# A decoder layer with an expert FFN on one core: where the expert search and its first dot products stand

## What was changed

Twelve of the first half's sixteen search items move to VectorE beside that half's query projection, where their queries stay in SBUF; the other four stand ahead of the second half's heads, with their scores beside the transposes. The heads take 24 dots each and the mix 12 per step, so that two blocks (256 dots) are done before the expert stage, for one. The expert stage opens with block 2's dots: 32 before the first pass, 16 and 36 in its halves, and the other 44 in the first half of the second pass.

```diff
+FIRST_DOTS = (32, 48, 84)
...
-E_GROUPS = SLOTS // E_ROWS
-E_MID, E_OUT, E_PQ = 8, 8, 8
-G_OUT = E_MID * (D // P) // E_ROWS
+E_SETS = 3
+E_BLOCKS = 2
+E_HEAD, E_MID, E_OUT, E_PQ = 24, 12, 8, 8
+G_MID = E_HEAD * NH // E_ROWS
+G_OUT = G_MID + E_MID * (D // P) // E_ROWS
 G_PQ = G_OUT + E_OUT * (D // P // 2) // E_ROWS
+E_GROUPS = G_PQ + E_PQ * (PH // 2) // E_ROWS
+S_MID, S_OUT, S_PQ = SLOTS, SLOTS + E_MID * (D // P), E_HEAD * NH
+assert S_OUT + E_OUT * (D // P // 2) == 2 * SLOTS and S_PQ + E_PQ * (PH // 2) == SLOTS
+TAIL_Q = PH // 2 - 1
...
-            return SLOTS * (n - 1) + k
+            return SLOTS * (n - E_BLOCKS) + k
+
+        def raised(n):
+
+            return n - E_BLOCKS + 1
...
-            if n == 1:
-                done = -(-SLOTS * 3 // 4 * (at_tile + 1) // DOT_TILES) + SLOTS // 4
+            if n == E_BLOCKS:
+                if at_tile < -HALF_T:
+                    done = FIRST_DOTS[0] + -(-(FIRST_DOTS[1] - FIRST_DOTS[0]) * (at_tile + NTILE + 1) // HALF_T)
+                elif at_tile < 0:
+                    done = FIRST_DOTS[1] + -(-(FIRST_DOTS[2] - FIRST_DOTS[1]) * (at_tile + HALF_T + 1) // HALF_T)
+                else:
+                    done = FIRST_DOTS[2] + -(-(SLOTS - FIRST_DOTS[2]) * (at_tile + 1) // DOT_TILES)
...
-                    s, r, g = k % E_ROWS, k // E_ROWS % 2, group + k // E_ROWS
+                    s, r, g = k % E_ROWS, k // E_ROWS % E_SETS, group + k // E_ROWS
                     pool.wait_ge(e_dots, E_ROWS * g + s + 1)
                     if s == 0:
-                        pool.wait_ge(e_blk, 48)
-                        pool.tensor_copy(icole[:, r, :], pidxe[:, bass.ds(slot + k, E_ROWS)]).then_inc(e_idx, 1)
+                        pool.tensor_copy(icole[:, r, :], pidxe[:, :, :].rearrange("p b k -> p (b k)")[:, bass.ds(slot + k, E_ROWS)]).then_inc(e_idx, 1)
...
+                if hf == 1:
+                    pool.wait_ge(TK.sem, TK.after("idx", early_item(TAIL_Q, 0)))
+                    with pool.Fori(0, NH) as h:
+                        u_rows(0, E_HEAD, E_HEAD // E_ROWS * h, E_HEAD * h)
+                    pool.wait_ge(TK.sem, TK.after("idx", early_item(TAIL_Q, 1)))
...
+            def early_scores(q, tb):
+
+                it = early_item(q, tb)
+                pe.wait_ge(tk_in, 16)
+                pe.wait_ge(QA.sem, QA.after("c1", 2 * q + 1))
+                if it >= NB:
+                    pe.wait_ge(TK.sem, TK.after("rest", it - NB))
                 for n in range(4):
-                    last = pe.matmul(ps[bank][:, P * n:P * n + P], tk.qs[q % 2][:, n, :], tk.skt[:, 4 * q + n, :], start=True, stop=True)
-                last.then_inc(*TP.mark(f"s{q}"))
+                    last = pe.matmul(ps[early_bank(it)][:, P * n:P * n + P], qst_all[4 * (q % 2) + n][:, P * tb:P * tb + P],
+                                     skt_all[:, 4 * q + n, :], start=True, stop=True)
+                last.then_inc(*TP.mark("s"))
...
+                if hf == 1:
+                    for tb in range(NB):
+                        pe.wait_ge(XV.sem, XV.after(f"lo{4 + tb}", 2 * hf))
+                        early_scores(TAIL_Q, tb)
...
+                    if hf == 1:
+                        pe.wait_ge(TK.sem, TK.after("rest", early_item(TAIL_Q, NB - 1)))
...
-                with pe.Fori(0, PH // 2) as e2:
-                    for e, t in ((2 * e2 + u, t) for u in range(2) for t in range(2)):
-                        it = PH * hf + e
-                        pe.wait_ge(QA.sem, QA.after(f"c{t}", it - 1))
-                        tile((t, t0 + T_PQ // 2 + e), x_hi, x_lo, KD, ps[t][:, :]).then_inc(*QP.mark(f"Q{t}"))
+                def query_tile(e, t):
+
+                    pe.wait_ge(QA.sem, QA.after(f"c{t}", PH * hf + e - 1))
+                    tile((t, t0 + T_PQ // 2 + e), x_hi, x_lo, KD, ps[t][:, :]).then_inc(*QP.mark(f"Q{t}"))
+
+                if hf == 0:
+                    for q in range(PH // 2):
+                        for n in range(4):
+                            query_tile(2 * q + n // 2, n % 2)
+                            if q:
+                                early_scores(q - 1, n)
+                else:
+                    pe.wait_ge(e_dots, E_ROWS + E_ROWS * G_PQ)
+                    raise_residual(2)
+                    with pe.Fori(0, PH // 2) as e2:
+                        for u in range(2):
+                            for t in range(2):
+                                query_tile(2 * e2 + u, t)
...
+                    if hf == 0:
+                        if e >= 4:
+                            act.wait_ge(TP.sem, TP.after("s", early_item(e // 2 - 2, NB - 1)))
+                        act.activation(qst_all[2 * (e % 4) + t][:, :], ps[t][:, :], ACT.Copy).then_inc(*QA.mark(f"c{t}"))
+                        return
...
+                    for tb in range(NB):
+                        for part in range(4):
+                            early_topk(TAIL_Q, tb, part)
+                    topk_gates(0, gex_all[:, :, :, :].rearrange("p b h k -> p (b h) k"), gsm_all, gex_all[:, :, :, :].rearrange("p b h k -> p (b h) k"))
...
-                            topk(0, h, n // 4, n % 4, 7)
+                            e_rows(E_HEAD * n // 16, E_HEAD * (n + 1) // 16, E_HEAD // E_ROWS * h, E_HEAD * h, 0)
...
-                            e_rows(2 * b, 2 * b + 2, E_MID // E_ROWS * j, E_MID * j)
+                            e_rows(E_MID * b // 4, E_MID * (b + 1) // 4, G_MID + E_MID // E_ROWS * j, S_MID + E_MID * j, 1)
...
+                else:
+                    for q in range(TAIL_Q):
+                        for tb in range(NB):
+                            for part in range(4):
+                                early_topk(q, tb, part)
...
-                dot(1, sub)
+                if sub < FIRST_DOTS[0]:
+                    dot(E_BLOCKS, sub)
...
-                    n = p + 1 + (i >= HALF_T)
-                    if n < NBLK and i - NTILE * (i >= HALF_T) < DOT_TILES:
-                        now = i - NTILE * (i >= HALF_T)
-                        first = SLOTS // 4 if n == 1 and i == 0 else 0 if i == HALF_T else dots_by(n, now - 1)
-                        for k in range(first, dots_by(n, now)):
+                    n = max(E_BLOCKS, p + 1 + (i >= HALF_T))
+                    now = i - NTILE * (n - p - 1)
+                    if n < NBLK and now < DOT_TILES:
+                        before = dots_by(n, now - 1) if i or p else FIRST_DOTS[0]
+                        for k in range(before, dots_by(n, now)):
...
```

More of the change, by code:

```diff
@@ L302, in layer @@
         h1e = at("h1e", [P, D])
[L303 to L307, removed]
+        pidxe = at("pidxe", [P, E_BLOCKS, SLOTS], U32)
+        icole = at("icole", [P, E_SETS, E_ROWS], U32)
+        coefe = at("coefe", [P, E_BLOCKS, SLOTS])
+        pgatee = at("pgatee", [P, E_BLOCKS, SLOTS])
+        dotse = at("dotse", [P, E_SETS, E_ROWS])
         o_hi = at("o_hi", [P, 3 * NH, HALF], F32R, offset=r_head)
@@ L324, in layer, with early_topk_tiles @@
         bmv = at("bmv", [P, NB, 4])
-        def topk_tiles(tag, offset):
+        skt_all = at("skt_all", [P, 2 * PH, P], offset=where["hf"])
+        qst_all = [at(f"qst_all{i}", [P, HALF]) for i in range(8)]
+        assert top[0] <= where["chain"] + 2048
+        def early_topk_tiles():
             t = Tiles()
[L328 to L347, removed]
-            return t
@@ L350, in layer @@
-        tk_tiles = [topk_tiles("_side", r_side)]
+            t.left = at("left_all", [P, 4, P], offset=where["ptp1"])
+            t.cand = over("cand_all", "left_all", [P, 2, TOPK, TOPK])
+            t.cleft = at("cleft_all", [P, 2, TOPK * TOPK])
+            t.pick = at("pick_all", [P, 4 * TOPK, TOPK], offset=where["ptp1"] + 2048)
+            t.iota = keys[:, 0:TOPK]
+            t.vals = at("vals_all", [P, 4, TOPK], offset=where["chain"] + 2048)
+            t.inds = at("inds_all", [P, 4, TOPK], U32)
@@ new lines, in early_topk_tiles @@
+            t.indf = at("indf_all", [P, 4, TOPK])
+            t.posu = at("posu_all", [P, 2, 2, TOPK], U32)
+            t.posf = at("posf_all", [P, 2, 2, TOPK])
+            t.got = at("got_all", [P, 2, 2, TOPK])
+            t.best = at("best_all", [P, 2, TOPK])
+            t.pos = at("pos_all", [P, 2, TOPK], U32)
+            assert top[0] <= where["inat"]
+            return t
+        early = early_topk_tiles()
+        gex_all = at("gex_all", [P, NB, PH, TOPK], offset=where["og"])
+        gsm_all = at("gsm_all", [P, 2, NB * PH])
@@ L477, in layer @@
         QA = Steps(sem("pq_act"), "c0 c1".split())
-        TP = Steps(sem("topk_pe"), [f"s{q}" for q in range(4)])
+        TP = Steps(sem("topk_pe"), ["s"])
         TA = Steps(sem("topk_act"), ["ex"])
[L480 to L483, removed]
+        TK = Steps(sem("topk_dve"), "max at rest max2 at2 indf cand cmax cat crest cmax2 cat2 pos1_ pos2_ posf eq in got idx gsub".split())
+        TG = Steps(sem("gates_dve"), "gsum grec gate".split())
         late_in = sem("late_in")
```

(115 more changed lines are left out.)

145 lines of the change are left out of this document (59 added, 86 removed).

## What the kernel has to compute

```python
def _peer(h, w_q, sub_keys, u_tab, v_tab):
    q = jnp.einsum('bsd,dk->bsk', h, w_q).reshape(b, s, PEER_HEADS, 2, PEER_DHALF)
    sc = jnp.einsum('bshpk,hpnk->bshpn', q, sub_keys).astype(jnp.float32)
    s1, i1 = lax.top_k(sc[..., 0, :], PEER_TOPK)
    s2, i2 = lax.top_k(sc[..., 1, :], PEER_TOPK)
    cand = (s1[..., :, None] + s2[..., None, :]).reshape(b, s, PEER_HEADS, PEER_TOPK * PEER_TOPK)
    cidx = (i1[..., :, None] * PEER_N_KEYS + i2[..., None, :]).reshape(b, s, PEER_HEADS, PEER_TOPK * PEER_TOPK)
    top, pos = lax.top_k(cand, PEER_TOPK)
    idx = jnp.take_along_axis(cidx, pos, axis=-1)
    gate = jax.nn.softmax(top, axis=-1)
...
    def block(args):
        xt, it, gt = args
        act = jax.nn.gelu(jnp.einsum('td,ted->te', xt, u_tab[it]), approximate=False)
        return jnp.einsum('te,ted->td', gt * act, v_tab[it])

h = _layer_norm(ALPHA * h + mix, ...);  h = _layer_norm(ALPHA * h + _peer(h, ...), ...)
```

## The kernel as it stood

| | |
|---|---|
| time, median of 3 runs | 4211.26 us (4208.39 to 4214.12) |
| profiled execution, span | 4209.9 us |
| TensorE (PE) busy | 3707.2 us, 88% |
| VectorE (DVE) busy | 2699.1 us, 64% |
| ScalarE (ACT) busy | 1325.8 us, 31% |
| GpSimd (POOL) busy | 1544.8 us, 37% |
| DMA traffic | 1133.39 MB, mean 269 GB/s |

### Profiler output for the unedited kernel

How to read it: one execution, slowest core, us unless ns; L and a number is a source line. 1 busy time by engine, 2 the same in 40 slices (tenths; PEclk the granted TensorE clock), 3 DMA queues, 4 the chain that set the end, 5 groups by cost and what they waited for, 6 DMA issues and landing times.

```text
span 4209.9 us, 45862 instructions
## 1 busy us (share of the span) xinstructions
PE 3707.2 (88%) x14431; PEld 2465.1 (59%) x14431; DVE 2699.1 (64%) x5477; ACT 1325.8 (31%) x2711; POOL 1544.8 (37%) x1317
## 2 busy tenths in 40 slices
PE   7999989899988799687348899799799999999998
PEld 5777768677777677565124355354454545545763
DVE  1444443207776676659898988989886868842550
ACT  1444432223434422135024042140330413314540
POOL 2555534230000077564454443443454444420000
PEclk9999999899999999897779999899899999999999
DMA  7667623355444287798999999999999999973557
GB/s 244 202 201 229 208 84 97 91 181 160 142 143 138 74 264 252 242 328 301 355 350 407 376 375 371 351 406 364 357 400 400 405 401 397 394 297 125 184 196 274
DMA packets 505251, 1133.39 MB, mean 269 GB/s; under 512 B 37932, under 2 KB 250076, under 8 KB 504832
## 3 DMA queue, kind: packets, MB, share of 16 engines
q1 hardware_dynamic: 336512, 570.42, 39.6%
q0 software_dynamic: 147456, 536.94, 33.7%
q10 hardware_dynamic: 21120, 24.12, 1.6%
HBM read 1044.28 MB, written 89.41 MB: 269 GB/s over the span
## 4 chain that ended last, share of the span: by engine, by line
PE 33%; DVE 14%; DMA 4%; issue 2%; ACT 1%; POOL 0%; DVEq 0%; ACTq 0%; SPq 0%
PE ps L1315 26%; DVE u_ring L2264 6%; PE ps L1301 4%; DMA u_ring<-in_peer_u,pidx 4%; PE ps L1348 2%; DVE split_v L2311 1%; ACT split_v L1740 1%; DMA v_ring<-in_peer_v 1%; DVE hot L2256 1%; DVE hot L2257 1%; PE h_up L1290 0%; DVE pick_own L1895 0%; DVE pick_own L1900 0%; DVE got_own L1903 0%; DVE inds_own L1858 0%
## 5 line engine op out<-in xcount | busy, mean ns | idle before, releaser
L1315 PE MATMUL ps<-v_ring,table 128*128 128x512 f32 x3584 | 1600.4, 598 | 21.6 <-DMA v_ring<-in_peer_v 20.3
L933 POOL DMA_INDIRECT u_ring<-in_peer_u,pidx x896 | 860.9, 961 | 1012.5 <-DVE coefe L2264 933.5
L2264 DVE CUSTOM_DVE_ANT_0 u_ring<-u_ring,h_up 128x1024 f32<-128x1024 f32 x896 | 1060.0, 1217 | 157.3 <-DMA u_ring<-in_peer_u,pidx 136.9
L1315 PEld LDWEIGHTS ps<-v_ring,table 128*128 128x128 f32 x3584 | 667.4, 192 | 780.4 <-issue 730.0
L882 POOL TENSOR_TENSOR w_lo<-w_raw,w_hi 128x1024 fp32r<-128x1024 f32 x120 | 298.4, 2492 | 712.6 <-ACT w_hi L1422 707.4
L992 PE MATMUL ps<-x_hi,w_hi 128*128 128x512 f32 x1280 | 520.5, 407 | 40.5 <-ACT w_hi L1422 31.7
L995 PE MATMUL ps<-x_lo,w_hi 128*128 128x512 f32 x1280 | 509.9, 398 | 0.0
L1301 PEld LDWEIGHTS ps<-hot,hot 128*128 128x128 f32 x2048 | 284.1, 204 | 180.0 <-issue 109.6
L1708 ACT ACTIVATE table<-ps 128x512 f32<-128x512 f32 (+3 forms) x256 | 229.0, 895 | 436.1 <-PE ps L1301 382.9
L1696 ACT ACTIVATE hot<-hot,by_slot 128x128 f32<-128x128 f32 x1024 | 321.1, 387 | 106.7 <-DVE hot L2256 90.4
L1301 PE MATMUL ps<-hot,hot 128*128 128x128 f32 x2048 | 295.6, 291 | 55.8 <-DVE hot L2257 31.4
(11 more groups left out here) (297 smaller groups left out, 4304.2 us busy)
## 6 DMA issues: line engine op xcount, KB each, us to landing
v_ring<-in_peer_v SPq DMA_DIRECT2D x576, 512.0 KB
w_raw<-in_w_in SPq DMA_DIRECT2D x88, 512.0 KB
wh_d<-w_hi SPq DMA_DIRECT2D x56, 512.0 KB, 2.7
wl_d<-w_lo SPq DMA_DIRECT2D x56, 512.0 KB, 4.2
w_hi<-wh_d SPq DMA_DIRECT2D x56, 512.0 KB, 3.7
w_lo<-wl_d SPq DMA_DIRECT2D x56, 512.0 KB, 3.8
u_ring<-in_peer_u,pidx POOLq DMA_INDIRECT x896
raw_mid<-in_w_branch SPq DMA_DIRECT2D x48, 256.0 KB
```

Source lines behind the costliest of these rows:

```text
L933: pool.indirect_dma_start(out=u_ring[:, slot_of(n, k), :], out_offset=None, in_=u_tab, in_offset=bass.IndirectOffsetOnAxis(ap=pidx[n % 2][ ...
L1315: last = pe.matmul(ps[2 * (n % 2) + c][:, :], table[:, row_of(n, i1), :], v_ring[:, j % V_TILES, HALF * c:HALF * c + HALF], start=(n == p ...
L2264: dve.tensor_tensor_reduce(out=u_ring[:, slot_of(n, k), :], in0=u_ring[:, slot_of(n, k), :], in1=h1_up[:, :, :].rearrange("p c n -> p (c n)"),
```

## Timing with the edit

The kernel needs nearly the same time, 0.46% more.

| | before | changed |
|---|---|---|
| time, median | 4210.41 us (4208.39 to 4214.12) | 4231.22 us (4225.14 to 4234.10) |
| ratio | 1 | 1.0046, 95% interval 1.0032 to 1.0061 |
| profiled execution, span | 4209.9 us | 4223.3 us |

The kernel became slower by 0.46%, about 20 us. (The median before is of four executions here; the 4211.26 us ahead of the change is of three of them.) The profiled execution of the changed kernel was its fastest, 13.4 us over that of before, and the next table accounts for those 13.4 us. Its bounds are first starts of instructions that both traces have.

What follows compares the result with a forecast made beforehand. TensorE was taken to bound the query projection and the second half's heads, VectorE the expert stage's opening. Terms +130, +45, -45, +10 and -134 sum to +6, with lost clock and late gathers +12: 4223 us, range 4165 to 4280.

Steps and rivals of the forecast that it cites:

- Bounds: First half's query projection bound by TensorE (20.0 of 20 us) with VectorE idle; expert stage opens on VectorE (39.0 of 40 us).
- The search beside the query projection: First half's query projection: twelve items, 192 us on VectorE from near 864 us, end the stage near 1056, not 925: +130.
- Heads: Second half: four items (64 us) ahead of the first head, about 20 hidden, +45; less search, 24 more dots, -45.
- The mix: Second half's gated mix: 12 dots per step for 8; VectorE has room, GpSimd and DMA engines near their limit: +10.
- The opening: Start of the expert stage: fewer dots at 1.22 us each in the opening pass and next half pass, -134.
- The first half of the first pass: Expert stage: loses 80 of 96 dots (98 us), of which other limits leave about -85.
- The next two half passes: Expert stage: opening pass's second half loses 36 of 72 dots (-43), the half pass after it 12 (-6).
- the sum of +12: Whole kernel: terms give +6, made +12 by TensorE's lost clock and late gathers, so 4223 us.
- the lost clock and late gathers: Clock that TensorE loses by waiting, and gathers that come late: raise the sum from +6 to +12.
- The strongest rival: Second half's heads hide the four items and run as fast as the first half's: about 4170 us; chance of faster 0.35.

## Looking back

### Why the time came out this way

The main cause of the slower kernel: work was moved out of one place where VectorE set the pace, the opening of the expert stage (-168 us), and put into two others that had no room for it. Twelve search items beside the first half's query projection cost 127 us, and four more dots in each step of the second half's mix cost 56 us. 127 + 56 and 4 us of small differences, less 0.6 us in the heads, 168, and 4.7 in the passes after the opening, is the +13.4 us of the profiled executions; the medians differ by 20.8 us.

- Bounds. The prediction said that the query projection is TensorE's with VectorE idle, and that VectorE alone sets the opening of the expert stage. Both are so. With 80 dots put back into the first half of the opening pass the kernel took 4332.64 us, 101 us more than the changed one, and the opening was as long as before (280.6 us for 277.4).
- The search beside the query projection, forecast at +130 us (twelve items of 16 us, started when five of sixteen tiles are done): +127. VectorE began at 869 us, not 864, and TensorE stands still for 73 us at the end, until 1061 us. With 36 wide passes added to those twelve items (46.3 us on VectorE) the heads began 46.6 us later, so the stage ends when VectorE does.
- Heads, forecast at +45 for the four items ahead of them and -45 for the search that leaves them: the first head took 34.8 us longer (161.4 for 126.6 us, from memory-query copy to memory-query copy), the other three together 35.4 less. The cancelling was right, and so, as far as it can be told, were the sizes: the other three heads each gained 11 to 13 us, and if the first gained as much, an estimate, the four items cost it 47 us and all four heads gained 47.
- The mix, forecast at +10: it took +56. This is the term that was wrong, by 46 us. The prediction saw "VectorE has room, but GpSimd and the DMA engines come near their limit" and judged by shares of busy time. GpSimd's one queue makes the low parts of the weights, which TensorE waits for, and asks for the rows. Counted with the gaps between its instructions, its own work in a step before the change was about 23 us (11.1 us of subtractions, eight gathers at 1.26 us, two index copies at 1.0 us) beside TensorE's 24.4 us. Four more gathers and one more copy make it 29.2 us, 4.8 us over TensorE's step: 38 us in eight steps, from rows that the trace of the kernel before has. A step became 31.4 us. The other 2.2 us are waits in the ring of row buffers: GpSimd asks for the fifth row only when VectorE has done with the first. A row takes some 6.5 us from issue to the end of its dot, so with four buffers twelve rows are three turns, some 20 us, beside the wide subtractions that the queue makes before and after them.
- The runs bear both limits out. Leaving out 3.9 us a step of GpSimd's subtractions gained nothing (4236.88 us), since the time turned into waits, more than half of them for VectorE's dots; two more row buffers gained 11 us (4219.91 us, ratio 1.0023), and GpSimd's queue then waited for no dot in the step read and still took 29.9 us; the two together gained 32 us (4198.94 us, 0.9972).
- The opening, forecast at -134: it gave -168. The first half of the first pass was charged at -85 because "other limits leave" that much of 98 us; there was no other limit. Eighty dots gave 107 us there, 1.33 each: VectorE had 89 us less to do and stood idle 15 us less, mostly because it waited less for rows. The next two half passes gave 61.5 for 49.
- So the mix's cost was 46 us too low and the opening's gain 34 us too low. The two errors nearly cancelled, and the sum of +12 came close to the +20 measured by luck as much as by sense. The 6 us that the forecast added for the lost clock and late gathers were not measured by themselves; the stretches above contain them.
- The strongest rival was that the heads, freed of the search, hide the four items ahead of them (4170 us). The heads were fast: the later ones took 114 to 115 us each, as little as those of the first half of the tokens (116 us). But they did not hide the items: the first head took 34.8 us longer, and by the estimate above it hid about 17 of their 64 us, close to the 20 of the forecast.

What stays open: why the stage became 9 us longer when only the three small subtractions were taken out; what held a step at 27.2 us with all six out and four buffers, where the three turns of the ring are about 20 us and GpSimd's work about 18; and how the last 24 us of the mix (219.4 for 195.4 us, with six buffers and three subtractions out) divide between VectorE's blocked adds and copies, landings and TensorE's waits. That was not tried.

### What to carry to other kernels

Before work is moved beside a stage, price it against the slack of the engine that will do it until that stage ends: here twelve items of 16 us did not fit into the some 60 us between the first scores and the end of the query projection, whatever they gained later. Where an in-order queue both asks for rows and makes something that the critical engine needs, add up its step with the gaps between its instructions, and count the turns of the ring of buffers (rows over buffers, times issue, landing and use) beside it; here GpSimd was full at a busy share of 73%. And when taking away work from a suspected queue gives nothing, look for a limit in front of it before clearing it: here the same work counted, 19.5 us of it, once the ring was opened.

### What the hardware showed

VectorE's add of two operands in SBUF (128x512, float32) took 0.69 us alone and up to 4.9 us when GpSimd was subtracting. This one, of the changed kernel, begins 0.4 us after two wide subtractions that take 4.73 us together, and ends only after both:

```profile
1728.21 4.73 POOL L897 TENSOR_TENSOR w_lo<-w_raw,w_hi 128x1024 fp32r<-128x1024 f32 x2
```

```profile
1728.61 4.88 DVE L2232 TENSOR_TENSOR macc<-macc 128x512 f32<-128x512 f32 x1
```

With six row buffers the small copy of four coefficients got into that place. It began 0.2 us before two wide subtractions (4.71 us together, from 1722.07 us on), ended with them and took 4.95 us instead of 0.18:

```profile
1721.86 4.95 DVE L2015 COPY coefe<-dotse 128x4 f32 x1
```

The product of `ps` and `sgate`, with one operand in PSUM, stayed at 0.69 us in every run. The Trainium skill, "SBUF — State Buffer", section "Who interferes with whom", says of this that an instruction of VectorE with two SBUF inputs contends with one of GpSimd that reads SBUF, and that the loser is blocked for the whole instruction, not slowed. The traces agree, with 4.88 for 0.69 us, and show that the block can last over two GpSimd instructions in a row. The small copy has one input, so the sentence on two inputs does not cover it; the row above is what shows that it was held up.

The granted clock of TensorE fell to 0.50 in the 60 us in which it stood still before the heads, as it did in the opening pass of the kernel before.
